# Two-layer decoder trunk with expert blocks: expert results read during the last main block, whose own rows are added by one-hot matmuls

**Trace summary.** How to read it: one execution, slowest core, us unless ns; L and a number is a source line. 1 busy time by engine, 2 the same in 40 slices (tenths; PEclk the granted TensorE clock), 3 DMA queues, 4 the chain that set the end, 5 groups by cost and what they waited for, 6 DMA issues and landing times.

```text
span 1721.6 us, 22997 instructions
## 1 busy us (share of the span) xinstructions
PE 1464.1 (85%) x9066; PEld 875.4 (51%) x9066; DVE 400.9 (23%) x798; ACT 273.3 (16%) x564; POOL 207.1 (12%) x403
## 2 busy tenths in 40 slices
PE   7899999999977777777899999999997777777771
PEld 6556565565544444444476576556554444444430
DVE  4445544240100000000153535324010000000003
ACT  2222222201100000000122323120110000000011
POOL 2000000012111111111000000001211111111111
PEclk9999999999999999999999999999999999999996
DMA  8211330479999999999651225047999999999994
GB/s 256 66 37 37 129 139 0 180 286 418 415 416 416 416 415 416 416 416 415 243 172 50 61 65 203 29 158 275 415 415 415 416 416 416 415 416 416 416 391 177
DMA packets 141919, 484.99 MB, mean 282 GB/s; under 512 B 13272, under 2 KB 62504, under 8 KB 107040
## 3 DMA queue, kind: packets, MB, share of 16 engines
q1 hardware_dynamic: 127280, 461.91, 67.6%
q0 software_dynamic: 11200, 17.17, 2.8%
q10 hardware_dynamic: 3376, 5.04, 0.8%
HBM read 479.34 MB, written 23.59 MB: 292 GB/s over the span
## 4 chain that ended last, share of the span: by engine, by line
PE 49%; DMA 43%; DVE 3%; SPq 2%; issue 1%; ACT 1%; POOL 0%; ACTq 0%; POOLq 0%; DVEq 0%
DMA up_w<-in_moe_w_up 29%; DMA RB<-in_moe_w_up 12%; PE banks L1189 11%; PE banks L1501 8%; PE banks L1195 7%; PE banks L1290 6%; PE banks L1516 4%; PE banks L1206 2%; PE banks L1250 1%; PE banks L1376 1%; PE banks L1400 1%; PE banks L1270 1%; PE banks L1388 1%; SPq L422 1%; PE banks L1183 1%
## 5 line engine op out<-in xcount | busy, mean ns | idle before, releaser
L1057 DVE TENSOR_TENSOR headw<-headw,banks 128x256 f32<-128x256 f32 x66 | 27.8, 421 | 884.8 <-PE banks L1501 884.8
L1501 PE MATMUL banks<-up_w,headw 128*64 128x256 f32 x1440 | 166.2, 384 | 42.4 <-DMA up_w<-in_moe_w_up 42.4
L1516 PE MATMUL banks<-down_w,headw 128*64 128x512 f32 x720 | 164.4, 597 | 44.4 <-ACT headw L676 33.6
L1501 PE MATMUL banks<-gate_w,headw 128*64 128x256 f32 x1440 | 164.8, 381 | 43.1 <-DMA gate_w<-in_moe_w_gate 41.4
L1189 PE MATMUL banks<-RA,headw 128*128 128x512 f32 x448 | 197.7, 596 | 0.0
L1501 PEld LDWEIGHTS banks<-gate_w,headw 128*64 128x64 f32 x1440 | 108.2, 137 | 115.9 <-issue 44.7
L532 POOL DMA_INDIRECT y<-headw x66 | 67.1, 1017 | 765.4 <-ACT headw L681 751.4
L1501 PEld LDWEIGHTS banks<-up_w,headw 128*64 128x64 f32 x1440 | 101.1, 138 | 105.4 <-DMA up_w<-in_moe_w_up 57.4
L1189 PEld LDWEIGHTS banks<-RA,headw 128*128 128x128 f32 x448 | 83.5, 190 | 106.7 <-issue 105.9
L1195 PE MATMUL banks<-headw,RA 128*128 128x128 f32 x1024 | 123.0, 278 | 0.0
L1195 PEld LDWEIGHTS banks<-headw,RA 128*128 128x128 f32 x1024 | 118.5, 194 | 3.7 <-issue 3.0
(11 more groups left out here) (185 smaller groups left out, 1300.6 us busy)
## 6 DMA issues: line engine op xcount, KB each, us to landing
gate_w<-in_moe_w_gate SPq DMA_DIRECT2D x45, 2048.0 KB, 29.6
up_w<-in_moe_w_up SPq DMA_DIRECT2D x45, 2048.0 KB, 29.0
down_w<-in_moe_w_down SPq DMA_DIRECT2D x45, 2048.0 KB, 30.0
att<-in_moe_w_gate SPq DMA_DIRECT2D x21, 2048.0 KB, 30.0
RB<-in_moe_w_up SPq DMA_DIRECT2D x21, 2048.0 KB, 29.2
RA<-in_moe_w_down SPq DMA_DIRECT2D x21, 2048.0 KB, 29.8
headw<-in_a_w_qkv SPq DMA_DIRECT2D x24, 512.0 KB, 5.9
headw<-in_b_w_qkv SPq DMA_DIRECT2D x24, 512.0 KB, 6.1
```

The source lines that it names most:

```text
L1057: eng.tensor_tensor(hh[b], sg[b], bank(4 + b, FF // 2), ALU.mult).then_inc(S.hh, 1)
L1501: last = eng.matmul(banks[CAP * hf:CAP * hf + CAP, m + b, 0:256], xgT[b][:, k % 4, k // 4, :], w[:, k, 256 * hf:256 * hf + 256], start=(k ...
L1516: last = eng.matmul(banks[CAP * hf:CAP * hf + CAP, 6 + b, :], hT[b][:, q % 2, CAP * (q // 2):CAP * (q // 2) + CAP], wd[:, q, 512 * hf:512 ...
```

**Old kernel.**

| what | value |
|---|---|
| time, median of 3 (lowest to highest) | 1723.98 us (1721.75 to 1724.23) |
| profiled execution: its own time, its span | 1723.42 us, 1721.6 us |
| PE busy | 1464.1 us (85%) |
| DVE, ACT, POOL busy | 400.9, 273.3, 207.1 us |
| chain that ended last | PE 49%, DMA 43% |
| DMA in the expert stages | 415 to 416 GB/s |
| scatters to y, whole run | 66 |

**Reference program.**

```python
for i in range(DEPTH):                       # 2
    hn = rmsnorm(h, norm_mix[i])
    h = h + (diff_attention(hn, ...) if i % 2 == 0 else stick_breaking_attention(hn, ...))
    h = h + hierarchical_moe(rmsnorm(h, norm_ffn[i]), ...)
return rmsnorm(h, norm_final)

def hierarchical_moe(h, ...):
    # group of 8 experts by argmax, the two best experts inside the group,
    # gate = group weight * normalised top-2 probability
    hid = jax.nn.silu(xb @ w_gate[e]) * (xb @ w_up[e])          # per block of rows of one expert
    y   = (hid @ w_down[e]) * gate
    # out[token] = sum of its two rows
```

**Patch.**

- y_dram is filled with zeros during attention (a DMA from a DRAM constant on ScalarE's queue, once per layer).
- The last main block (block 31) is no longer scattered. Its scaled rows stay in SBUF (ylast), a one-hot matrix (sel) is built from its row numbers in the first lap of six blocks (after block 3), and after it TensorE computes eight products sel x ylast (combine) into the eight PSUM banks, which VectorE adds to h.
- SP reads y_dram once blocks 0 to 30 have been scattered and the gate product of block 30 is done. The y buffers are the third gate buffer and gate_w[0].
- Overflow blocks now scatter to an array of their own (y_over), which is zeroed and read only if n_over > 0. Their zero fill waits for the adds of y (y_added), their weights come behind it in the SP queue, and their results are read and added behind them.
- The first head's weights of layer 1 go to up_w[0]; norm_final is loaded before the reads of y; the scaling of the norm before layer 1 moves from VectorE to ScalarE; add_results adds everything to h before the norm starts; fewer dummy matmuls (12 calls of a quarter of the width instead of 21).

```diff
...
@@ -247,14 +246,21 @@
         blk = cut("att", [2, NT])
         pos = cut("att", [2, NT])
         at_pos = cut("headw", [2 * NT, 2 * CAP])
+        used["headw"] = 0
+        sel = cut("headw", [KT, SEQ // KT])
+        ylast = cut("headw", [FF])
         at_blk = cut("att", [2 * NT, NBLK])
         at_val = cut("att", [2 * NT, 3, NBLK])
         cmp = cut("att", [NOV, E])
         bexp = cut("att", [NOV])
         bexpI = cut("att", [NOV + 2]).bitcast(I32)
-        novF = cut("att", [3])
-        novI = cut("att", [3]).bitcast(I32)
+        novF = cut("att", [4])
+        novI = cut("att", [4]).bitcast(I32)
+        xlast = cut("att", [4])
+        lo = cut("att", [CAP])
+        hi = cut("att", [KT])
         assert used["att"] <= 4096, used
+        gfinal = at_val.rearrange("p m c n -> p (m c n)")[:, 0:D]
 
         def wide(t):
             return t.rearrange("p (a n) -> p a n", a=KT)
@@ -277,8 +283,9 @@
         yidx = [cut("headw", [1]).bitcast(I32) for _ in range(2)]
         xidx = [cut("headw", [1]).bitcast(I32) for _ in range(2)]
         assert used["headw"] <= 6144, used
-        ybuf = [gate_w[i // 2][:, 4 * (i % 2):4 * (i % 2) + 4, :].rearrange("p a n -> p (a n)")
-                for i in range(NT)]
+        ybuf = [t[:, 4 * a:4 * a + 4, :].rearrange("p a n -> p (a n)")
+                for t in (weights[2][0], gate_w[0]) for a in range(2)]
+        headw_b = up_w[0][:, 0:6, :].rearrange("p a (b n) -> p (a b) n", n=P).rearrange("p (s k) n -> p s k n", s=3)
 
         rw_in = (osb.rearrange("p a b -> p (a b)"), wT)
 
@@ -289,6 +296,7 @@
 
 
         xn_dram = [nc.dram_tensor(f"xn{l}", (SEQ * 2, D // 2), F32, kind="Internal").ap() for l in range(2)]
+        y_over = [nc.dram_tensor(f"y_over{l}", (YROWS, D // 2), F32, kind="Internal").ap() for l in range(2)]
         y_dram = [nc.dram_tensor(f"y{l}", (YROWS, D // 2), F32, kind="Internal").ap() for l in range(2)]
 
 
...
@@ -357,22 +367,32 @@
             yield t[s][:, 0:512], bank(3 * s)
             yield t[s][:, 512:BW].rearrange("p (a n) -> p a n", a=2), banks[:, 3 * s + 1:3 * s + 3, 0:384]
 
-        def overflow(eng, l, one):
+        def overflow(eng, l, one, first=None, last=None):
 
             eng.wait_ge(r_be, l + 1)
             n_over = eng.value_load(novI[0:1, 0:1], min_val=0, max_val=NOV)
             with eng.If(n_over > 0):
+                if first:
+                    first()
                 with eng.Fori(LAPS, LAPS + NOV // 6 + 1) as it:
                     for c in range(2, 8):
                         with eng.If(n_over + E > it * 6 + c):
                             one(it, c)
+                if last:
+                    last()
+
+        def scattered(it, c, late):
+
+            n = (it * 3 + c // 2) * 16
+            return n - 16 * (c % 2) if late else n
 
         def all_blocks(eng, l):
 
 
             for b in range(2):
                 n = eng.value_load(novI[0:1, 1 + b:2 + b], min_val=MAIN, max_val=MAIN + NOV // 2)
-                wait_alone(eng, passes[l].ysc[b], n * 16, passed[eng.engine])
+                y = eng.value_load(novI[0:1, 3:4], min_val=MAIN - 1, max_val=MAIN + NOV // 2) if b else n
+                wait_alone(eng, passes[l].ysc[b], y * 16, passed[eng.engine])
                 wait_alone(eng, passes[l].gin[b], n * 16 + 16, passed[eng.engine])
                 wait_alone(eng, passes[l].xgT[1 - b], n + b, passed[eng.engine])
 
@@ -397,8 +417,9 @@
             def head_weights(layer, j, b, wait):
                 if wait:
                     eng.wait_ge(v_ps, HEADS_A * layer + j - 1)
+                to = headw_b if layer == 1 and isinstance(j, int) and j == 0 else headw[:, b, :, :, :]
                 for s in range(3):
-                    eng.dma_start(headw[:, b, s, :, :], wqkv[layer][:, :, bass.ds(j * P + s * D, P)]) \
+                    eng.dma_start(to[:, s, :, :], wqkv[layer][:, :, bass.ds(j * P + s * D, P)]) \
                        .then_inc(aw_in[b], 16)
 
             def attention_weights(layer):
@@ -444,10 +465,10 @@
             attention_weights(0)
             for l in range(2):
                 S = passes[l]
-                if l == 1:
-                    eng.wait_ge(h_done, 8)
                 for c in range(2):
                     gate(S, c, 0, c)
+                    if l == 1 and c == 0:
+                        eng.wait_ge(v_ps, HEADS_A + 1)
                     up(S, c, 0, c)
 
                 eng.wait_ge(wo_ps, 8 * l + 1)
@@ -467,19 +488,39 @@
                 for c in range(2):
                     whole(S, LAPS * 6 + c, LAPS, c)
 
+                if l == 1:
+                    eng.wait_ge(r_pos, l + 1)
+                    eng.dma_start(gfinal, I["norm_final"].partition_broadcast(P)).then_inc(gfinal_in, 16)
+                for b in range(2):
+                    eng.wait_ge(S.ysc[b], (MAIN - b) * 16)
+                eng.wait_ge(S.gate, E - 1)
+
+                def read(t, done):
+                    yv = t.rearrange("(t r) n -> t (r n)", r=2 * TOPK)
+                    for i in range(NT):
+                        eng.dma_start(ybuf[i], yv[i * P:(i + 1) * P, :]).then_inc(done[i], 16)
+                read(y_dram[l], y_in)
+
+                def first():
+                    eng.wait_ge(y_added, NT * (l + 1))
+                    eng.dma_start(y_over[l], I["c_zero"]).then_inc(S.o_zero, 16)
+
                 def extra(it, c):
                     e = eng.value_load(bexpI[0:1, bass.ds(it * 6 + c - E, 1)], min_val=0, max_val=E - 1)
                     whole(S, e, it, c)
-                overflow(eng, l, extra)
-                all_blocks(eng, l)
-                yv = y_dram[l].rearrange("(t r) n -> t (r n)", r=2 * TOPK)
-                for i in range(NT):
-                    if l == 0 and i == 1:
-                        head_weights(1, 0, 0, False)
-                    eng.dma_start(ybuf[i], yv[i * P:(i + 1) * P, :]).then_inc(y_in[i], 16)
+
+                def last():
+                    all_blocks(eng, l)
+                    read(y_over[l], [S.o_in] * NT)
+                    eng.wait_ge(S.o_add, TOPK * NT)
+                overflow(eng, l, extra, first, last)
                 if l == 0:
+                    eng.wait_ge(S.up, E - 1)
+                    head_weights(1, 0, 0, False)
+                    for b in range(2):
+                        eng.wait_ge(S.gin[b], (MAIN + 1) * 16)
+                    eng.wait_ge(h_done, 8)
                     attention_weights(1)
-            eng.dma_start(gfinal, I["norm_final"].partition_broadcast(P)).then_inc(gfinal_in, 16)
             for i in range(NT):
                 eng.wait_ge(norm_hr, 16 + i + 1)
                 eng.dma_start(out[0, i * P:(i + 1) * P, :], hr[4][:, i, :]).then_inc(out_done, 16)
@@ -520,16 +561,22 @@
                                        in_offset=bass.IndirectOffsetOnAxis(ap=rows, axis=0),
                                        bounds_check=SEQ * 2 - 1, oob_is_err=False).then_inc(S.gin[b], 16)
 
-            def one_block(S, it, c):
+            def one_block(S, it, c, late=False):
                 b = c % 2
+                final = isinstance(it, int) and it * 6 + c == E - 1
                 if not early(it, c, 2):
-                    wait(S.ysc[b], (it * 3 + c // 2) * 16)
+                    wait(S.ysc[b], scattered(it, c, late))
                 own.done(eng.tensor_copy(yidx[b], rowI[:, 1, bass.ds(it * 6 + c, 1)]))
                 eng.tensor_copy(ygate[b], rgate[:, bass.ds(it * 6 + c, 1)]).then_inc(S.meta, 1)
                 wait(S.xt, it * 6 + c + 1)
                 gather(S, b, it * 6 + c + 2)
+                if final:
+                    return
+                if early(it, c, 1):
+                    wait(y_zero, 16 * (S.l + 1))
                 wait(S.ysb, it * 6 + c + 1)
-                eng.indirect_dma_start(out=y_dram[S.l][:, :],
+                to = y_over if late else y_dram
+                eng.indirect_dma_start(out=to[S.l][:, :],
                                        out_offset=bass.IndirectOffsetOnAxis(ap=yidx[b], axis=0),
                                        in_=ysb[b], in_offset=None,
                                        bounds_check=YROWS - 1, oob_is_err=False).then_inc(S.ysc[b], 16)
@@ -564,6 +611,9 @@
             for l in range(2):
                 norm(1 + 2 * l)
                 S = passes[l]
+                for b in range(2):
+                    eng.memset(picked[b], 0.0).then_inc(cleared, 1)
+                wait(cleared, 2 * (l + 1))
                 wait(r_tab, 2 * (l + 1))
                 blocks(S)
 
@@ -574,10 +624,9 @@
                 def extra(it, c):
                     if c == 2:
                         own.enter(it, LAPS, 12)
-                    one_block(S, it, c)
-                overflow(eng, l, extra)
+                    one_block(S, it, c, True)
+                overflow(eng, l, extra, lambda: wait(S.o_zero, 16))
                 own.sem, own.base, own.n = pool_own, 0, kept
-                all_blocks(eng, l)
```

(114 more changed lines are left out.)

**Outcome.** Slower: a run takes 1.6% more time than it did.

The changed kernel takes 1750.77 us (median of 4, 1748.67 to 1752.33), the kernel before 1723.95 us (median of 4, 1721.75 to 1724.23): ratio 1.0158, 95% interval 1.014 to 1.0175. It is slower by 26.8 us. The profiled execution has a span of 1750.5 us.

The account below looks back on a forecast made before the run. Expert stages were taken as bound by weight transfers (about 15.2 us per block), then a serial tail. Layer 1 loses 32 to 42 us, less 9 gained: +28, some for a lower clock, giving 1752 us, range 1738 to 1767.

Parts of the forecast that it names:

- Layer 0 gains: End of layer 0: y is read behind block 30's scatter, the projection starts near 857 us instead of 865.88, 9 us gained.
- Which layer overflows: Layer 1 runs 34 scatters, so 32 main and 2 overflow blocks; the page's 66 leave 32 for layer 0.
- The 1704 us forecast for the case: If layer 1 took no overflow branch: both layers' tails shorten, by 9 and 11 us, to 1704 us; faster 0.04.
- The late weights: Layer 1, overflow blocks: weights load behind y's adds and the zero fill; last up_w lands near 1703 to 1713, against 1678.25.
- The fill: Layer 1, before the overflow weights: 4.2 MB of zeros from DRAM to DRAM into y_over, 10 to 20 us.
- The second tail: Layer 1's end, after the overflow scatter: 3 us to reads, 12 reading, 11 adds, 8 norm, 5 output; end near 1754 to 1764.
- The clock: Layer 1, after the idle time: a lower clock takes some of the +28 us; no separate size given.

**Why the prediction was right.**

The main cause: in the changed kernel the overflow blocks come behind the reading of y, and layer 1 has two of them (blocks 32 and 33). Before, their weights flowed in the same stream as those of the main blocks and y was read once. Now the stream stops, a second result array is zeroed, the two blocks' weights are loaded, and then a whole tail of scatter, read, adds and norm is paid as before. With the overflow blocks put back behind the main ones, scattered to y, the kernel took 1716.18 us instead of 1750.77: the order, with the second array that it needs, costs 34.6 us. Between these two traces, 29.5 us lie from block 31 to block 33 (61.8 against 32.3) and 6.3 us behind block 33 (46.7 against 40.4). Its rival, that the zero fill alone is the loss, fell: with the fill moved into attention the kernel still took 1740.56 us, against 1724.88 for the kernel before beside it.

Point by point, against a forecast of 1752 us (1738 to 1767) and a measured 1750.77 us:

- Layer 0 gains. The forecast was 9 us, with the projection starting near 857 us. It started at 857.67 instead of 865.88, and the next attention's first scores came 8.7 us earlier. Right. The reads of y ran behind block 30's scatter (issued from 830.0 us, landed at 844.3), and the adds of the one-hot products ended 4.5 us behind the others. About 1 us of the 8.7 is not from this: at block 31's hidden product the changed kernel already stood at 832.62 us against 833.50. No run separates the early read from the smaller edits at this place (the head weights' buffer, the scaling on ScalarE, fewer dummy matmuls).
- Which layer overflows. The counts of the scatters (66 in all, 34 of them in layer 1, against 32 experts) gave two overflow blocks in layer 1 and none in layer 0. This step decides the sign: with the overflow rows left out of both kernels, the changed one took 1672.76 us and the other 1692.38 us. For that case the forecast had both tails shorter, by 9 us in layer 0 and 11 us in layer 1, together 20; the pair shows 19.6. The sum held, the split did not: in the traces of the pair 11.5 us are there at block 31 of layer 1 and 9.0 come behind it, so two misses cancel, and that the sum agrees so closely is luck. Why the first is 2.8 us more than the 8.7 of the kernels with overflow blocks is not shown. The 1704 us forecast for the case is 1724 less these 20: it leaves in the sum the weight time of the two blocks, and as a time without them it is 31 us too high.
- The late weights. The forecast's times in layer 1 leave out the gain of layer 0, so 8.7 us are added to the measured ones here. Forecast: the adds of y done near 1666 us, the last up weights there at 1703 to 1713. Measured: 1657.9 + 8.7 = 1666.6, and 1700.0 + 8.7 = 1708.7. From block 31 to block 33 the trace has 61.8 us where it had 31.3. Of these 30.5 us more, 11.6 go with the fill (61.8 less 50.2). The other 18.9 stand beside two things in the trace with the fill moved: 4.2 MB of y read in the stream, 10.1 us at 415 GB/s, and a stream at 68 and 179 GB/s for 12 us, which is 8.4 us of full rate. Together these are 18.5 us, an estimate from the rates; no run moves them apart.
- The fill. Forecast 10 to 20 us; moving it into attention brought 10.2 us. Its low end held: 4.2 MB from DRAM to DRAM cost about what 4.2 MB of weights cost. The stretch of the fill alone shows 350 GB/s, against 416 with weights.
- The second tail. Forecast 3 + 12 + 11 + 8 + 5 = 39 us behind the last scatter (with its own 11 us to the scatter the end is 1753 to 1763 us, where it wrote 1754 to 1764); measured 1750.5 - 1710.9 = 39.6 us: 3.0 to the reads, 12.3 to their landing, 10.1 for eight adds, 9.2 from there to the last norm tile's end, 4.9 of output. It is 7.1 us more than in the kernel before, from block 33 on, because the eight adds wait for all four reads and the norm for all eight adds; before, tiles were read, added and normed in overlap.
- The clock. The forecast let a lower clock add something. This term was wrong. The clock did fall: granted 0.50 (1.2 GHz) while TensorE stood idle, 0.71 and 0.68 over the gate products of blocks 32 and 33, which took 5.14 and 5.36 us where 3.67 is usual. But the one of block 33 ended at 1700.05 us, just as the up weights landed (1700.0), so it hid behind the load and cost nothing that shows. The forecast's sum does not hang on it.

On the DMA engines' side, the Trainium skill, page DMA: Bandwidth & Descriptors, section Issuing engines are not separate DMA queues, says that DMAs of all issuing engines run on the same 16 DMA engines and interleave. The trace of the changed kernel agrees in GpSimd's scatters: beside SP's transfers, at 824.24 us, one took 5.75 us to land, and 2.60 us at 1710.89, where nothing else was under way. The reads of y, the late fill and the weights are all issued by SP and say nothing on it. Taking the 4.2 MB of the fill out of SP's stream brought 10.2 us, while the fill of y on ScalarE's queue during attention, where the DMA share of the kernel before was 0.32, did not show in the time.

**What to carry to other kernels.**

When work is moved behind a point "that hardly ever comes", count in the profile how often it comes: here 34 scatters for 32 blocks told that the rare path runs. In a stage bound by a stream of weights, a load issued behind results of computation leaves the stream idle: here 12 us at 68 and 179 GB/s, even with the fill moved. Order the issues so that all weights go first, conditional ones too, and put the reads that depend on results behind them; here that was worth 34.6 us. The early read of results gained in layer 0, where its block is the last (8.7 us with the smaller edits beside it), and nothing in layer 1 where an overflow block ended the stream (40.4 us from block 33 to the end, 39.6 before).

**What was not expected of the hardware.**

The fill from DRAM to DRAM ran at 350 GB/s in the rows at a DMA share of 0.99 to 1.02, not at half the rate of the loads, although every byte is read and written there. Each byte counts once in this figure: 350 GB/s over the 12 us of the two stretches are the 4.2 MB of the array.

The weight stream holds 414 to 416 GB/s. The Trainium skill, page DMA: Bandwidth & Descriptors, section Where 436 GB/s comes from, says that for transfers between HBM and SBUF the HBM side binds at about 358 GB/s per core, which it gives as the 716 GB/s of a stack over two cores. This kernel runs on one core and its rows stand above that figure; the measurement decides.

The one-hot products use 64 rows of the array each, in pairs. TensorE's timeline of the kernel after, and for comparison products on all 128 rows in its chain of waits:

```profile
1648.84 3.70 PE L1634 MATMUL banks<-headw 64*128 64x512 f32 x16 [0.87 <-ACT headw L735]
```

```profile
883.48 13.93 PE banks L1276 x32
```

Sixteen instructions of 512 columns took 3.70 us, 0.23 us each, where 32 of the same width on all 128 rows take 13.93 us, 0.435 us each. A single instruction lasts as long in both (median 589 and 592 ns); what halves is the distance from one to the next, so the two halves of the array overlap, and the eight products cost about half of the 7.0 us that sixteen instructions would take at 0.435. The Trainium skill, page TensorE: Matmul & The Clock Gate, section The mechanism under Part 3: Packing small matmuls — row/col tiling, describes such overlap of products at different row groups; the trace agrees.
